# Decay terms read from stored running sums, and a new order of the first layer's head steps

**Profile.** How to read it: one execution, slowest core, us unless ns; L and a number is a source line. 1 busy time by engine, 2 the same in 40 slices (tenths; PEclk the granted TensorE clock), 3 DMA queues, 4 the chain that set the end, 5 groups by cost and what they waited for, 6 DMA issues and landing times.

```text
span 1148.1 us, 21693 instructions
## 1 busy us (share of the span) xinstructions
PE 1123.5 (98%) x8770; PEld 1066.0 (93%) x8770; DVE 763.8 (67%) x1205; ACT 601.4 (52%) x946; POOL 103.0 (9%) x112
## 2 busy tenths in 40 slices
PE   8999999999999999999999999999999999999997
PEld 8987888889989999999987999999999879999997
DVE  6854587666667799995573677775665436777653
ACT  6764556543574666655432544445567645444453
POOL 0010111014520043330000000000000000000000
PEclk9999999999999999999999999999999999999999
DMA  9433433334435455535632555535653125555451
GB/s 344 167 153 110 184 111 110 111 111 169 162 138 188 164 184 191 206 126 194 229 120 79 215 186 187 198 130 190 233 184 117 45 74 220 186 187 184 146 188 64
DMA packets 30125, 186.14 MB, mean 162 GB/s; under 512 B 3488, under 2 KB 3744, under 8 KB 13024
## 3 DMA queue, kind: packets, MB, share of 16 engines
q1 hardware_dynamic: 29472, 184.01, 45.0%
q10 hardware_dynamic: 576, 1.05, 0.3%
HBM read 183.99 MB, written 1.05 MB: 161 GB/s over the span
## 4 chain that ended last, share of the span: by engine, by line
PE 80%; DVE 11%; issue 4%; ACT 3%; DMA 1%; DVEq 0%; SPq 0%; ACTq 0%
PE bank L854 62%; PE bank L902 5%; DVE acc L2134 3%; DVE w_lo L1742 3%; PE bank L911 1%; PE O L1240 1%; ACT w_hi L1331 1%; DVE pr L2124 1%; PE S L1141 1%; PE bank L936 1%; PE T L1213 1%; ACT pr L1567 1%; PE S L835 1%; PE bank L946 1%; PE S L1153 1%
## 5 line engine op out<-in xcount | busy, mean ns | idle before, releaser
L1331 ACT ACTIVATE w_hi<-ring 128x1024 fp32r<-128x1024 f32 (+2 forms) x348 | 316.6, 958 | 325.1 <-PE bank L854 323.9
L1742 DVE TENSOR_TENSOR w_lo<-ring,w_hi 128x1024 fp32r<-128x1024 f32 (+2 forms) x348 | 370.4, 1105 | 149.3 <-ACT w_hi L1331 147.8
L854 PE MATMUL bank<-xh,w_hi 128*128 128x256 f32 x1600 | 451.4, 282 | 0.5 <-DVE w_lo L1742 0.5
L854 PE MATMUL bank<-xl,w_hi 128*128 128x256 f32 x1600 | 446.2, 279 | 0.0
L854 PE MATMUL bank<-xh,w_lo 128*128 128x256 f32 x1600 | 446.2, 279 | 0.0
L854 PEld LDWEIGHTS bank<-xh,w_hi 128*128 128x128 f32 x1600 | 300.8, 188 | 3.0 <-issue 1.9
L854 PEld LDWEIGHTS bank<-xl,w_hi 128*128 128x128 f32 x1600 | 300.9, 188 | 0.2
L854 PEld LDWEIGHTS bank<-xh,w_lo 128*128 128x128 f32 x1600 | 300.8, 188 | 0.0
L854 PE MATMUL bank<-hid_hi,w_hi 128*128 128x256 f32 x528 | 147.6, 280 | 1.0 <-DVE w_lo L1742 1.0
L854 PE MATMUL bank<-hid_lo,w_hi 128*128 128x256 f32 x528 | 147.4, 279 | 0.0
L854 PE MATMUL bank<-hid_hi,w_lo 128*128 128x256 f32 x528 | 147.1, 279 | 0.0
(11 more groups left out here) (306 smaller groups left out, 1621.1 us busy)
## 6 DMA issues: line engine op xcount, KB each, us to landing
ring<-w_up SPq DMA_DIRECT2D x22, 1024.0 KB, 4.7
ring<-w_upa SPq DMA_DIRECT2D x22, 1024.0 KB, 4.8
ring<-w_upb SPq DMA_DIRECT2D x22, 1024.0 KB, 4.7
ring<-w_gate SPq DMA_DIRECT2D x12, 1024.0 KB, 4.8
ring<-w_down SPq DMA_DIRECT2D x16, 704.0 KB, 4.2
ring<-w_downa SPq DMA_DIRECT2D x16, 704.0 KB, 4.1
ring<-w_downb SPq DMA_DIRECT2D x16, 704.0 KB, 4.1
ring<-w_xbc SPq DMA_DIRECT2D x6, 1024.0 KB, 4.8
```

Source lines behind the costliest of these rows:

```text
L854: last = mm(out, lhs, rhs, start=(start and k == 0 and (a, b) == (0, 0)), **kw, stop=(whole and k == ks[-1] and (a, b) == (1, 0)))
L1331: A(w_hi[:, q % 2, a:e], raw[:, a:e], ACT.Copy).then_inc(hi_ready, 1)
L1742: last = V.tensor_tensor(w_lo[:, q % 2, a:e], raw[:, a:e], w_hi[:, q % 2, a:e], ALU.subtract)
```

**Starting point.**

| | before |
|---|---|
| measured time, median of 3 runs | 1150.91 us (1150.71 to 1151.23) |
| profiled execution, its own time | 1149.86 us |
| its span | 1148.1 us |
| PE busy | 1123.5 us (98%) |
| DVE busy | 763.8 us (67%) |
| ACT busy | 601.4 us (52%) |
| POOL busy | 103.0 us (9%) |
| chain that ended last | PE 80%, DVE 11%, issue 4%, ACT 3% |

**Computes.**

```python
# fox: scores get a difference of running sums of the forget gate
log_f = jax.nn.log_sigmoid(f_raw + b_f)
F = jnp.transpose(jnp.cumsum(log_f, axis=1), (0, 2, 1))
s = s + Fq[..., :, None] - F[..., None, :]
return jnp.where(k_idx[None, :] <= q_idx[:, None], s, -jnp.inf)

# ssd: a decay from running sums weights C.B, head by head
dt = jax.nn.softplus(dt_raw + dt_bias)
a_cum = jnp.cumsum(dtc * A, axis=2)
seg = a_cum[:, :, :, None] - a_cum[:, :, None, :]
decay = jnp.where(causal, jnp.exp(jnp.where(causal, seg, 0.0)), 0.0)
cb = jnp.einsum('bcign,bcjgn->bcijg', Cc, Bc)
y_diag = jnp.einsum('bcijg,bcijgh,bcjghp->bcighp', cb, decay, xdt)

# ahead of the ssd heads
xBC = jax.nn.silu(causal_dwconv(xBC, conv_w, conv_b))
# the branches are joined
merged = g[:, :, 0] * y_a + g[:, :, 1] * y_b + g[:, :, 2] * y_c
```

**Patch.** The running sums of the forget gate and of the ssd steps are made once, by six small matmuls (`cs`). ACT copies them out; the 24 rows go to DRAM and come back, each broadcast to 128 partitions, on SP's queue (`row`). POOL adds a row to the causal mask (fox), or to minus the running sum of the partition and takes the minimum with zero (ssd). PE makes no decay any more: DVE adds G to the fox scores where it added the mask before, and ACT takes the exponential of G directly for ssd.

The ticks of the first layer get a list of their own: units of half size are put so that the ticks hold different amounts of dense work than before, the softmax's division (`P`) is a step of its own, the splits of later weights (`sh` on ACT, `sl` on DVE) and the evacuation (`ev`) of a tick's units stand in the next tick, and a convolution's tanh (`tn`) and end (`fn`) one tick later still. The other layers' ticks stay as they were.

```diff
     def ticks(heads, fill):
...
-            for h in (t - 2, t - 1):
-                if h in range(n) and heads[h][1] % 2 and (heads[h][0] == "ssd") == (h == t - 1):
-                    out += [("D", *heads[h])] + ([("L", *heads[h])] if heads[h][0] in BRANCHES else [])
+            out += [("D", *heads[t - 2])] if t >= 2 and heads[t - 2][1] % 2 else []
             out += [("C", *heads[t - 1])] if 1 <= t <= n else []
-            out += [("B", *heads[t])] if t < n else []
+            out += [("B", *heads[t])] + ([("P", *heads[t])] if heads[t][0] in SOFTMAX else []) if t < n else []
...
-    dense = [("g", "xbc", n) for n in range(6)] + [("g", "z", n) for n in range(4)]
-    dense += [(("g", "gate", 4 + n), ("g", "brf", n))[m] for n in range(4) for m in (0, 1)]
-    dense += [(("g", "gate", n), ("g", "brm", n))[m] for n in range(4) for m in (0, 1)]
-    dense += [("g", "gate", n) for n in range(8, 12)]
...
+    dense = [[(X, 0)], [(Z, 0)], [(X, 1)], [(Z, 1)], [(X, 2)], [(Z, 2)], [(X, 3)], [(X, 4)],
+             [(Z, 3, 0), ("xt", 0), (Z, 3)], [(X, 5, 0), ("xt", 1), (X, 5)], [(GT, 4, 0), ("xt", 2), (GT, 4)],
+             [(BF, 0), (GT, 5, 0)], [(GT, 5), (BF, 1)], [(GT, 6, 0), ("xt", 3), (GT, 6)],
+             [(BF, 2), ("cb", 0), ("cb", 1), (GT, 7, 0)], [(GT, 7), (BF, 3)],
+             [(GT, 0)], [(GT, 1, 0)], [(GT, 1)], [(BM, 0)], [(GT, 2, 0)], [(GT, 2), (BM, 1)], [(GT, 3, 0)], [(GT, 3)],
+             [(BM, 2)], [(BM, 3)], [(GT, 8)], [(GT, 9, 0)], [(GT, 9)], [(GT, 10, 0)], [(GT, 10)], [(GT, 11)], [], []]
+    rows_at = {0: (6, 7), 13: (0, 1), 15: (2, 3), 17: (4, 5), 19: (6, 7), 20: (8, 9), 21: (10, 11), 23: (12, 13), 24: (14, 15)}
+
+    def first_layer(heads):
...
+            out += [("A", *heads[t])] + ([("B", *heads[t])] if ssd else []) if t < n else []
+            out += [("sh", *g) for g in made[-1:]] + [("tn", *g) for g in conv]
+            out += [("D", *h) for h in ends]
+            out += [("C", *heads[t - 1])] if 1 <= t <= n else []
+            out += [("B", *heads[t])] if t < n and not ssd else []
+            out += [("sl", *g) for g in made[-1:]]
+            out += [("P", *heads[t])] if t < n and not ssd else []
+            out += [("fn", *g) for g in conv]
+            out += [("L", *h) for h in ends if h[0] in BRANCHES]
+            out += [("ev", *g) for g in made]
+            out += [("G", *heads[t + 1])] if t + 1 < n else []
+            conv = [g for g in made if g[0] == "xbc"]
+            made = [g for g in dense[t] if len(g) == 2 and g[0] in TICKED]
+            for g in dense[t]:
+                if g[0] not in TICKED:
+                    out.append(g)
+                elif len(g) == 3:
+                    out.append(("half", *g[:2]))
+                else:
+                    out.append(("g", *g))
+                    if g != made[-1]:
+                        out += [("sh", *g), ("sl", *g)]
+            out += [("row", "ssd" if t else "fox", h) for h in rows_at.get(t, ())]
...
+                    sp.dma_start(row_of(k, h), rows_d[line:line + 1, :].partition_broadcast(P))\
+                        .then_inc(row_here(k, h)[0], 16)
...
             def scores(s):
                 _, k, h = s
+                if k == "ssd":
+                    return
                 b = s_bank(s)
-                if k == "ssd":
-                    n["decay"] += 1
-                    pe.wait_ge(decay_ready, n["decay"])
-                    H = G[:, h % 2, :]
-                    mm(b[:, 0:S], H[:, 0:P], C("le_ones"), start=True, stop=False)
-                    mm(b[:, P:S], H[:, P:2 * P], C("le_ones", 0, P), start=False, stop=True)
-                    mm(b[:, S:384], H[:, 2 * P:384], C("le_ones", 0, P), start=True, stop=True)\
-                        .then_inc(s_done, 1)
-                    return
...
                 if k == "fox":
...
-                    mm(b[:, 0:P], q[:, 0:P], key[:, 0:P], start=True, stop=False)
-                    mm(b[:, 0:P], C("le8_ones8", 0, P), g[:, 0:P], start=False, stop=True)
-                    mm(b[:, P:384], q[:, P:S], key, start=True, stop=False)
-                    mm(b[:, P:S], C("le8_ones8", P, S), g[:, 0:P], start=False, stop=False)
-                    mm(b[:, P:384], C("le8_ones8", 0, P), g[:, P:384], start=False, stop=True)\
-                        .then_inc(s_done, 1)
+                    mm(b[:, 0:P], q[:, 0:P], key[:, 0:P], start=True, stop=True)
+                    mm(b[:, P:384], q[:, P:S], key, start=True, stop=True).then_inc(s_done, 1)
...
+                elif s[0] == "cs":
+                    b = t_bank(s)
+                    pe.wait_ge(f_ready, 1)
+                    le, ones = C("le_ones", 0, P), C("ones")
+                    more = dict(start=False, stop=False, skip_group_check=True)
+                    v0, v1 = steps[:, 0, FOX_H:24], steps[:, 1, FOX_H:24]
+                    mm(b[:, S:S + SSM_H], le, v0, start=True, stop=False, skip_group_check=True)
+                    mm(b[:, S + SSM_H:S + 2 * SSM_H], le, v1, **more)
+                    mm(b[:, S + SSM_H:S + 2 * SSM_H], ones, v0, **more)
+                    mm(b[0:24, 0:P], steps[:, 0, :], le, **more)
+                    mm(b[0:24, P:S], steps[:, 1, :], le, **more)
+                    mm(b[0:24, P:S], steps[:, 0, :], ones, start=False, stop=True, skip_group_check=True)\
+                        .then_inc(t_done, 1)
...
                 if k == "ssd":
-                    act.wait_ge(s_done, u + 1)
+                    act.wait_ge(decay_ready, FOX_H + h + 1)
...
-                    A(pr[:, r, 0:384], b[:, 0:384], ACT.Exp, bias=C("zero")).then_inc(s_free[u % 2], 1)
...
+                    A(pr[:, r, 0:384], G[:, r, 0:384], ACT.Exp, bias=C("zero")).then_inc(decayed, 1)
+                    return
...
+                        if k == "fox":
+                            dve.wait_ge(decay_ready, h + 1)
                         stt(sc[:, r, 0:384], b[:, 0:384], SC64 if k == "fox" else SC_MLA,
-                            C("m_fox" if k == "fox" else "m_mla"), ALU.mult, ALU.add).then_inc(s_free[u % 2], 1)
+                            G[:, r, 0:384] if k == "fox" else C("m_mla"), ALU.mult, ALU.add).then_inc(s_free[u % 2], 1)
...
-                Q.tensor_scalar(g[:, 0:P], C("gt_ones_gt", 0, P), v[:, 0, h:h + 1], None, ALU.mult)
-                Q.tensor_scalar(g[:, P:384], C("gt_ones_gt", P, 384), v[:, 1, h:h + 1], None, ALU.mult)\
-                    .then_inc(decay_ready, 1)
...
+                if k == "fox":
+                    Q.tensor_tensor(g[:, 0:P], R[:, 0:P], C("m_fox", 0, P), ALU.add)
+                    Q.tensor_tensor(g[:, P:384], R, C("m_fox", P, 384), ALU.add).then_inc(decay_ready, 1)
+                    return
+                c0, c1 = (sums[:, o + h:o + h + 1] for o in (0, SSM_H))
+                Q.tensor_scalar(g[:, 0:S], R, c0, 0.0, ALU.add, ALU.min)
+                Q.tensor_scalar(g[:, S:384], R[:, P:S], c1, 0.0, ALU.add, ALU.min).then_inc(decay_ready, 1)
```

More of the change, by code:

```diff
@@ L96, in constants @@
     put("le_ones", np.concatenate([le, one], 1))
-    put("gt_ones_gt", np.concatenate([gt, one, gt], 1))
-    put("le8_ones8", np.concatenate([le, one], 1) / SC64)
     causal = np.where(col <= row, 0, NEG)
@@ L249 @@
 BRANCHES = ("fox", "mla")
+SOFTMAX = ("fox", "mla", "mema", "memb")
+TICKED = ("xbc", "z", "gate", "brf", "brm")
 def order():
@@ L288, in order @@
     st += [("g", "uk", 0), ("nm", "m3"), ("g", "uk", 1), ("sq", "m4"), ("rope", 2)]
-    st += [("nm", "m4"), ("sq", "m5"), ("g", "uv", 0), ("g", "uv", 1), ("rope", 3)]
+    st += [("nm", "m4"), ("sq", "m5"), ("rows",), ("g", "uv", 0), ("g", "uv", 1), ("rope", 3)]
     for t in range(5, 8):
-        st += [("g", "memkv", t - 4), ("nm", f"m{t}")] + ([("sq", f"m{t + 1}")] if t < 7 else [])
+        st += [("row", "fox", 2 * t - 10), ("row", "fox", 2 * t - 9), ("g", "memkv", t - 4), ("nm", f"m{t}")] + ([("sq", f"m{t + 1}")] if t < 7 else [])
     def ticks(heads, fill):
@@ L307, in ticks @@
         return out
-    dense = [("g", "xbc", n) for n in range(6)] + [("g", "z", n) for n in range(4)]
-    dense += [(("g", "gate", 4 + n), ("g", "brf", n))[m] for n in range(4) for m in (0, 1)]
-    dense += [(("g", "gate", n), ("g", "brm", n))[m] for n in range(4) for m in (0, 1)]
-    dense += [("g", "gate", n) for n in range(8, 12)]
[L314 to L327, removed]
-        return out
@@ L330, in order @@
-    st += ticks([("fox", h) for h in range(8)] + [("mla", h) for h in range(8)] +
-                [("ssd", h) for h in range(SSM_H)], beside)
+    X, Z, GT, BF, BM = "xbc", "z", "gate", "brf", "brm"
+    dense = [[(X, 0)], [(Z, 0)], [(X, 1)], [(Z, 1)], [(X, 2)], [(Z, 2)], [(X, 3)], [(X, 4)],
[4 more added lines that the diff above has]
+             [(BM, 2)], [(BM, 3)], [(GT, 8)], [(GT, 9, 0)], [(GT, 9)], [(GT, 10, 0)], [(GT, 10)], [(GT, 11)], [], []]
@@ new lines, in order @@
+    rows_at = {0: (6, 7), 13: (0, 1), 15: (2, 3), 17: (4, 5), 19: (6, 7), 20: (8, 9), 21: (10, 11), 23: (12, 13), 24: (14, 15)}
```

(168 more changed lines are left out.)

13 lines of the change are left out of this document (3 added, 10 removed).

**Effect.** Run time went down by 2.1%.

The kernel after takes 1126.24 us (median of four runs, 1125.87 to 1126.74) against 1150.81 us before: ratio 0.9785, 95% interval 0.9774 to 0.9797. That is 24.6 us less. The profiled execution took 1126.41 us.

A forecast was written before the change was run, and what follows sets the result against it. The prediction took PE to bound the head stage: 1150.9 us, less 24.1 of decay matmuls, plus 1.3 of small ones, less 3 of waits returned, plus 3 of new waits, about 1128 us, range 1122 to 1137.

The forecast's parts named there:

- 24.1 us of decay matmuls gone: Head stage, PE: 1.27 us less in each of 8 fox heads, 0.87 us in each of 16 ssd heads.
- 1.3 us of small ones added: PE: six small matmuls for the running sums, 0.22 us each, added to the time.
- 3 us of waits back by the new order: PE's three waits for mla probabilities, 4.3 us in all; even units and earlier scores return about 3 us.
- 3 us of new waits: Head stage: DVE near its limit among fox heads, POOL's G against half-unit ssd ticks; 3 us added.
- PE's time comes off the end nearly whole: Head stage: PE bounds it and carries the chain of waits, so PE work removed shortens the kernel nearly in full.
- The slower case that the prediction named: DVE and POOL set 32 shortened ticks, PE waits about 0.8 us more in each, 26 us; about 1154 us; slower 0.03.
- even units and scores ahead of splits: First layer's order: these two were expected to return about 3 us of PE's 4.3 us of mla waits.
- DVE's room: Fox heads: DVE busy 52.23 of 68 us, which shrink to about 58 us, so DVE comes near its limit.

**Why the time came out near the forecast, and which step was wrong.**

The prediction was 1128 us (1122 to 1137); 1126.24 us was measured. Its sum was 24.1 us of decay matmuls gone, 1.3 us of small ones added, 3 us of waits back by the new order, 3 us of new waits.

- **The matmuls: right in size.** 24.1 us were read from the chain of before, 1.27 us for each of 8 fox heads and 0.87 us for each of 16 ssd heads. With as many matmuls of the same widths put back into the kernel after, made from constants and read by no one, the kernel took 1149.2 us, 23.0 us more. The six small ones take 1.34 us.
- **Waits: the size was off.** The 4.3 us of waits for the mla probabilities all went, and 0.6 us of new waits for weights came, not 3 us; so waits gave about 3.7 us net where the sum had 3 - 3, nothing.
- **A cost that the sum had not.** Behind the heads, where the change touches nothing, the kernel after lost 3.5 us by the profiles (816.2 against 812.7 us). 2.2 us of it lie in two long rows of matmuls, which were as slow in every kernel with stored sums and as fast as before in the one other kernel with PE's decays; why stays open. It took the place of the new waits that did not come, so that 1126 us stands so near 1128 us is in part luck.
- **The step that failed: that PE's time comes off the end nearly whole because PE was busy for 68.00 of 68 us, and that the order is worth 3 us beside it.** The prediction did say "as long as the other engines keep up", but took that as met by DVE's busy time, and added the two as if each stood alone. With the running sums alone, in the old order, the kernel took 1149.4 us, only 1.8 us less than before; with the new order alone, 1145.2 us, 6.0 us less; with both, 24.6 us less. The slower case that the prediction named, DVE and POOL setting the shortened ticks, is what the sums alone run into, with DVE and ACT (POOL is on no chain of waits there): with the old order it would have been near the truth (1154 us named, 1149.4 measured).
- **Main cause.** The decay matmuls were 24 us of PE time, and the new order is what lets them come off. In the old order DVE and ACT went through a round of 8.70 to 9.05 us, 8.84 us on the mean, in each fox tick with a convolution: convolution, split of weights, end of the convolution, scores, exponential, next convolution. PE's tick was 8.56 us before, so the round fell behind it by 1.1 us in five turns and never held it; with PE's work in a tick down to 7.20 us, PE waited for it, 7.8 us among the fox heads; among the mla heads the 4.3 us of waits became 5.2 us. Among the ssd heads a way of 11.22 us for two ticks, from a unit's end through the split and the ssd weights to the values, took the place of the 11.17 us that PE had needed. Behind such waits PE's granted clock fell as well, twice, to 0.55 and 0.54 for some 3 us each, and two units took 7.16 and 6.79 us instead of 5.6 us. The new order takes the next head's scores ahead of the split and puts evacuation and convolution later, and PE's ticks follow each other almost without a gap: one wait of 0.6 us in the whole head stage, which went from 212.5 to 184.3 us.
- **Which part of the order.** The prediction named even units and scores ahead of splits. With evacuation and convolution put back into the unit's own tick the kernel took 1145.8 us, 19.6 us more than after; with the splits put back ahead of the scores 1138.3 us, 12.0 us more; with the units in their old sequence 1127.8 us, 1.6 us more, which the intervals do not tell from nothing; so the even units, one of the two things that the prediction named, are not shown to give anything, and the later evacuation and convolution, which it did not name, cost the most when they alone were undone. These numbers don't add up to the gain: with either of the first two undone PE waits again, 17.0 us and 8.6 us in all.
- **How the slack was misread.** The prediction took DVE's room from its busy time: 52.23 of 68 us, 77%. But of the other 15.8 us DVE waited 7.4 us for ACT's exponentials and 4.6 us for ACT or PE ahead of a convolution, by its groups in that stretch. These waits are links of the round, so that time was not free for a shorter tick in the old order. After, DVE is busy for 49.22 of 57 us, 86%, and PE still does not wait.

The Trainium skill's page "Perfetto Trace Analysis", section "Identifying the Most-Contended Engine", says to find the engine with the highest occupancy, to judge TensorE by its FLOP utilization and the busy share of its weight loads, and to optimize that engine first. The traces agree that PE is it, with weight loads at 93% of the span before and after; but taking 24.1 us from it alone gave 1.8 us here, and the measurement decides: what stood next was a round on two engines that were busy for 77% and 57% of the fox heads, and its period, not their occupancy, told of it.

**What to carry to other kernels.**

Before time is counted as gained from the engine that is always busy, look for the next round behind it: take one step that repeats (here ACT's first step of a convolution, every 8.84 us on the mean), follow it over DVE and ACT from one turn to the next in the timeline, and compare its period, not their busy shares, with the tick as it will be. A round that doesn't wait for the busiest engine and is as long as its tick is the next limit. Where engines run their parts of a list in order, what stands ahead of the next tick's scores on each of them is the lever: put the work that the next tick doesn't need (evacuation, convolution, splits of later weights) behind what it does. And two changes that each give little alone can give much together, so try them in all four combinations before one is dropped. Compare the stage that was changed, too, and not only the whole: here 3.5 us were lost behind it, in steps that are the same.

**What the runs showed of the hardware.**

POOL's writes of G slowed beside DVE. In the timeline of the kernel after, POOL and DVE start at the same time:

```profile
140.00 1.82 POOL L2336 TENSOR_TENSOR G<-merged,cst 128x256 f32<-128x256 f32 x1
```

```profile
140.00 2.91 DVE L1806 TENSOR_TENSOR w_lo<-ring,w_hi 128x1024 fp32r<-128x1024 f32 x2
```

In the kernel with the sums alone the same two did not meet: POOL's operation took 0.72 us and DVE's pair 2.35 us. Here POOL's took 1.10 us longer and DVE's 0.56 us. The Trainium skill, page "SBUF — State Buffer", section "Who interferes with whom", says that a DVE instruction with two inputs in SBUF contends with a GpSimd instruction that reads SBUF, and calls the ports that they share an exclusive lock. The trace agrees: they took turns. DVE's first instruction of the pair ended at 141.21 us after 1.22 us, as it does alone; POOL's ended 0.61 us behind it, and DVE's second took 1.77 us. It cost nothing here: PE had no wait among the fox heads.

PE's granted clock among the heads was 1.00 before and after, and fell there in the three kernels in which PE waited most (the sums alone in the old order, the splits put back ahead of the scores, evacuation and convolution put back into the unit's own tick). In the last of them PE was busy for 1.99 us of the 3.37 us up to 173.37 us, then had 0.50, its lower level of 1.2 GHz, up to 176 us, and a unit's 48 matmuls took 7.10 us; a like unit at 141.00 us had taken 5.62 us.
